# Three token blocks of x ahead of the first modulation panel, two behind it

## The edit

Only blocks 0, 1 and 2 of x are loaded ahead of panel 0; blocks 3 and 4 are loaded behind panel 0 and quarter 0 of `w_in`. Squares, root and norms are made in two groups, 0 to 2 and 3 to 4; the second group's squares stand on ACT behind `h_chunk(1)`, its norms on DVE between `mod_rows_out(1)` and `split_lo` of quarter 1. Scale, shift and split of blocks 3 and 4 have their own steps, one panel later: `rest_transposes` on PE, `rest_chunk` and `rest_lo` on DVE, `rest_hi` on ACT. `z_first(0)` now stands ahead of `mod_early(1)`, and two chunks' transposes stand inside that panel.

```diff
-            for b in range(TB):
+            for b in range(FIRST):            # FIRST = 3
+                x_rows_in(b)
...
             for n in range(MOD_EARLY):
                 early_panel(n)
                 ring_in(n)
+                if n == 0:
+                    for b in range(FIRST, TB):
+                        x_rows_in(b)
...
             def h_chunk(k):
-                nc.scalar.activation(hf_rows(k)[:, 0:L_LAT], ps[:, k % 2, :], ACT.Identity,
+                nc.scalar.activation(hf, ps[:, k % 2, 0:FIRST * P], ACT.Identity,
                                      bias=B1[:, 0, k:k + 1], scale=A1[:, 0, k:k + 1]).then_inc(S["hf_lat"], 1)
                 act.wait_ge(S["hf_lat"], k + 1)
+                nc.scalar.copy(hS[:, 0, k, 0:FIRST * P], hf).then_inc(S["hT_lat"], 1)
+
+            def rest_hi(k):
                 act.wait_ge(S["hf_ctx"], k + 1)
-                nc.scalar.copy(hS[:, 0, k, :], hf_rows(k)).then_inc(S["hT_lat"], 1)
+                nc.scalar.copy(hS[:, 0, k, FIRST * P:TOK], rest_rows(k)).then_inc(S["rest_hi"], 1)
             for r in range(4):
                 split_hi(("in", 0, r))
                 h_chunk(2 * r)
                 h_chunk(2 * r + 1)
+                if r == 0:
+                    block_roots(FIRST, TB)
+                else:
+                    rest_hi(2 * r - 2)
+                    rest_hi(2 * r - 1)
+            rest_hi(KC - 2)
+            rest_hi(KC - 1)
...
+            def rest_chunk(k):
+                dve.wait_ge(S["h_trc"], k // 2 + 1)
+                if k >= 2:
+                    dve.wait_ge(S["rest_lo"], k - 1)
+                for c in range(2):
+                    o = (2 * (k % 2) + c) * P
+                    ins = ts(rest_rows(k)[:, c * P:(c + 1) * P], ps[:, 2, o:o + P], A1[:, c, k:k + 1], B1[:, c, k:k + 1], ALU.mult, ALU.add)
+                ins.then_inc(S["hf_ctx"], 1)
...
             for n in range(1, MOD_EARLY):
                 mod_rows_out(n)
-                h_lo(2 * n - 1)
+                if n == 1:
+                    block_norms(1, FIRST, TB)
                 split_lo(("in", 0, n))
                 mod_columns(n)
-                h_ctx(2 * n)
+                rest_chunk(2 * n - 2)
+                rest_chunk(2 * n - 1)
                 h_lo(2 * n)
-                h_ctx(2 * n + 1)
-            h_lo(KC - 1)
+                rest_lo(2 * n - 2)
+                h_lo(2 * n + 1)
+                rest_lo(2 * n - 1)
...
             mod_early(0)
-            ctx_transposes(0)
             h_transposes(0)
             h_transposes(1)
             mod_cols(0)
...
-            mod_early(1)
             pe.wait_ge(S["lam_cp"], 2)
             z_first(0)
-            mod_cols(1)
+            mod_early(1, range(KC - 2))
             h_transposes(2)
             h_transposes(3)
+            mod_early(1, range(KC - 2, KC))
             z_first(1)
+            mod_cols(1)
+            rest_transposes(0)
             mod_early(2)
```

More of the change, by code:

```diff
@@ L150, in build @@
             "hi lo cond_rows rows_tr cols_ready zero_pads bmod_in hf_lat hf_ctx cat_hi cat_lo xT_lo aT_lo consts rms1 xn_ready "
-            "lam_prod lam_mm lam_cp lam_exp "
+            "lam_cp lam_exp rest_hi rest_lo "
             "mod_q mod_ev mod_sum mod_row col_mm a1_ready modst0 modst1 modout0 modout1 h_tr h_trc hT_lat hT_ctx "
@@ L211, in build, with rest_rows @@
         vrow = work[0:23, P:2 * P]
+        def rest_rows(k):
+            return work[:, 2 * TOK + 256 * (k % 2):2 * TOK + 256 * (k % 2 + 1)]
         def early_slot(j):
@@ L237, in build @@
         CONV_BANK = 6
+        FIRST = 3
         WO_BANK = (6, 6, 6, 0, 2)
@@ L674, in split_hi, with block_roots @@
                 nc.scalar.copy(spl[:, (4 * n + r) % SPLIT, 0, 0:m], raw[:, q % RAW, 0:m]).then_inc(S["hi"], 1)
[L676 to L682, removed]
+            def block_roots(lo, hi):
+                for b in range(lo, hi):
+                    act.wait_ge(x_in[b], 16)
+                    link(nc.scalar.activation(junk, x[:, b, :], ACT.Square, accum_out=ssq[:, b:b + 1]))
+                nc.scalar.activation(rt[:, lo:hi], ssq[:, lo:hi], ACT.Sqrt, bias=epsc, scale=1.0 / D).then_inc(S["rms1"], 1)
+            block_roots(0, FIRST)
             def h_chunk(k):
+                hf = work[:, TOK * (k % 2):TOK * (k % 2) + FIRST * P]
                 act.wait_ge(S["a1_ready"], k // 2 + 1)
@@ L1071, in _, with block_norms @@
             link(ts(subg, subg, 1.0 - LAM_INIT, None, ALU.mult))
[L1072 to L1077, removed]
+            tt(lamp, lamq[:, 0:1], lamq[:, 1:2], ALU.mult).then_inc(S["cols_ready"], 1)
+            def block_norms(n, lo, hi):
+                dve.wait_ge(S["rms1"], n + 1)
+                link(nc.vector.reciprocal(rstd[:, lo:hi], rt[:, lo:hi]))
+                for b in range(lo, hi):
+                    ts(x[:, b, :], x[:, b, :], rstd[:, b:b + 1], None, ALU.mult).then_inc(S["xn_ready"], 1)
+            block_norms(0, 0, FIRST)
             def split_lo(item):
@@ L1102, in mod_columns, with rest_lo @@
                 ts(col(183), epsc, 1.0, None, ALU.mult).then_inc(S["a1_ready"], 1)
[L1104 to L1113, removed]
             def h_lo(k):
                 dve.wait_ge(S["hT_lat"], k + 1)
-                tt(hS[:, 1, k, :], hf_rows(k), hS[:, 0, k, :].bitcast(F32), ALU.subtract).then_inc(S["hT_ctx"], 1)
+                hf = work[:, TOK * (k % 2):TOK * (k % 2) + FIRST * P]
+                tt(hS[:, 1, k, 0:FIRST * P], hf, hS[:, 0, k, 0:FIRST * P].bitcast(F32), ALU.subtract).then_inc(S["hT_ctx"], 1)
+            def rest_chunk(k):
[6 more added lines that the diff above has]
+                ins.then_inc(S["hf_ctx"], 1)
+            def rest_lo(k):
+                dve.wait_ge(S["rest_hi"], k + 1)
+                tt(hS[:, 1, k, FIRST * P:TOK], rest_rows(k), hS[:, 0, k, FIRST * P:TOK].bitcast(F32), ALU.subtract).then_inc(S["rest_lo"], 1)
             dve.wait_ge(S["bmod_in"], 16)
@@ L1121, in _ @@
             mod_columns(0)
-            h_ctx(0)
-            h_ctx(1)
             h_lo(0)
-            dve.wait_ge(S["lam_mm"], 1)
+            dve.wait_ge(S["rows_tr"], 3)
             nc.vector.tensor_copy(lamw[:, 0:1], ps[:, 6, 0:1]).then_inc(S["lam_cp"], 1)
             nc.vector.tensor_copy(lamw[:, 1:2], ps[:, 3, 0:1]).then_inc(S["lam_cp"], 1)
+            h_lo(1)
             for n in range(1, MOD_EARLY):
                 mod_rows_out(n)
-                h_lo(2 * n - 1)
+                if n == 1:
+                    block_norms(1, FIRST, TB)
                 split_lo(("in", 0, n))
                 mod_columns(n)
-                h_ctx(2 * n)
+                rest_chunk(2 * n - 2)
+                rest_chunk(2 * n - 1)
                 h_lo(2 * n)
-                h_ctx(2 * n + 1)
-            h_lo(KC - 1)
+                rest_lo(2 * n - 2)
+                h_lo(2 * n + 1)
+                rest_lo(2 * n - 1)
+            rest_chunk(KC - 2)
+            rest_chunk(KC - 1)
+            rest_lo(KC - 2)
+            rest_lo(KC - 1)
             split_lo(SPLITS[2][0])
@@ L1615, in _, with mod_early @@
             PASSES = ((0, 0), (0, 1), (1, 0))
-            def mod_early(n):
+            def mod_early(n, ks=range(KC)):
                 if n >= 2:
                     pe.wait_ge(S["a1_ready"], n - 1)
-                for k in range(KC):
+                for k in ks:
                     j = 4 * n + k // 2
@@ L1715, in _ @@
             h_transposes(7)
+            rest_transposes(2)
             z_first(5)
             z_first(6)
+            rest_transposes(3)
             z_first(7)
@@ L1742, in z_rows @@
                 for k in range(KC):
+                    if g in (FIRST, FIRST + 1):
+                        pe.wait_ge(S["rest_lo"], k + 1)
                     part_ready(n, k)
```

30 lines of the change are left out of this document (15 added, 15 removed).

## The program it belongs to

```python
def layer(x, mod, p, lam, lam_init, rope, ctx_kv):
    shift1, scale1, gate1, shift2, scale2, gate2 = mod     # SiLU(cond) @ w_mod + b_mod, in 6 parts
    h = rmsnorm(x, p['g_pre1']) * (1 + scale1) + shift1
    out, k, v = token_mixer(h, p, lam, lam_init, rope, ctx_kv)   # z = h @ w_in -> q, k, v, conv columns
    x = x + gate1 * rmsnorm(out, p['g_post1'])
    h = rmsnorm(x, p['g_pre2']) * (1 + scale2) + shift2
    x = x + gate2 * rmsnorm(hier_moe(h, p), p['g_post2'])
    return x, k, v
```

## Baseline

| | before |
|---|---|
| median of 3 executions | 679.32 us |
| the profiled execution, its own time | 680.02 us |
| span of its profile | 678.2 us |
| PE busy | 650.2 us, 96% of the span |
| DVE busy, ACT busy | 504.1 us, 414.4 us |
| mean granted PE clock | 0.987 |
| first matmul of a panel | 12.4 us |
| first `z_first` | 24.1 us |
| first `z_rows` | 50.9 us |

### Profiler output for the unedited kernel

How to read it: one execution, slowest core, us unless ns; L and a number is a source line. 1 busy time by engine, 2 the same in 40 slices (tenths; PEclk the granted TensorE clock), 3 DMA queues, 4 the chain that set the end, 5 groups by cost and what they waited for, 6 DMA issues and landing times.

```text
span 678.2 us, 10840 instructions
## 1 busy us (share of the span) xinstructions
PE 650.2 (96%) x3498; PEld 527.2 (78%) x3498; DVE 504.1 (74%) x736; ACT 414.4 (61%) x625; POOL 93.9 (14%) x153
## 2 busy tenths in 40 slices
PE   2999999999999999999989899999999999999993
PEld 0577767889999987778859688888888888888871
DVE  2666567666436478765578999898999989899986
ACT  5552122244535459874445678888888888888863
POOL 2032000075000000000011210000000000270251
PEclk9999999999999999999979999999999999999997
DMA  9965778549321243006797999999999999999886
GB/s 324 386 239 179 265 240 254 150 149 354 95 94 43 83 155 125 1 1 233 270 334 265 352 375 418 421 419 420 421 419 413 401 420 421 416 399 374 315 300 155
DMA packets 77146, 188.15 MB, mean 277 GB/s; under 512 B 7823, under 2 KB 29380, under 8 KB 77108
## 3 DMA queue, kind: packets, MB, share of 16 engines
q1 hardware_dynamic: 65408, 153.11, 60.6%
q0 software_dynamic: 7392, 22.47, 9.9%
q10 hardware_dynamic: 4310, 12.10, 4.4%
HBM read 166.12 MB, written 21.53 MB: 277 GB/s over the span
## 4 chain that ended last, share of the span: by engine, by line
PE 82%; DVE 6%; DMA 4%; SPq 2%; issue 2%; ACT 2%; POOL 1%; ACTq 0%; DVEq 0%; POOLq 0%
PE ps L1976 22%; PE ps L1996 11%; PE ps L1745 10%; PE ps L1769 8%; PE ps L1801 7%; PE ps L1773 5%; PE ps L1844 2%; PE ps L1819 2%; PE ps L1678 2%; PE ps L1959 2%; SPq L385 2%; PE ps L1835 2%; PE ps L1643 1%; DMA raw_ring<-in_w_mod 1%; DMA catT_mem<-token_rows,token_lists 1%
## 5 line engine op out<-in xcount | busy, mean ns | idle before, releaser
L1976 PE MATMUL ps<-split_ring,split_rows 128*128 128x512 f32 x756 | 176.5, 392 | 1.6 <-DVE split_rows L1457 1.0
L1976 PEld LDWEIGHTS ps<-split_ring,split_rows 128*128 128x128 f32 x756 | 140.6, 188 | 31.3 <-DVE split_rows L1457 1.2
L1362 DVE TENSOR_TENSOR split_ring<-qkv_mem,split_ring 128x1024 fp32r<-128x1024 f32 x126 | 146.4, 1222 | 22.0 <-ACT split_ring L848 22.0
L848 ACT CAST split_ring<-qkv_mem 128x1024 fp32r<-128x1024 f32 x126 | 123.2, 1052 | 12.2 <-ACT catT_mem L971 9.3
L1996 PE MATMUL ps<-split_ring,split_rows 128*128 128x512 f32 x360 | 86.4, 395 | 0.0
L1769 PE MATMUL ps<-split_rows,split_ring 128*128 128x384 f32 x288 | 85.6, 345 | 0.2
L1996 PEld LDWEIGHTS ps<-split_ring,split_rows 128*128 128x128 f32 x360 | 66.6, 188 | 13.7
L1773 PE MATMUL ps<-split_rows,split_ring 128*128 128x256 f32 x288 | 76.9, 280 | 0.0
L1362 DVE TENSOR_TENSOR split_ring<-raw_ring,split_ring 128x1024 fp32r<-128x1024 f32 x64 | 74.2, 1221 | 0.0
L1745 PE MATMUL ps<-split_ring,split_rows 128*128 128x512 f32 x288 | 68.0, 393 | 0.0
L848 ACT CAST split_ring<-raw_ring 128x1024 fp32r<-128x1024 f32 x64 | 62.4, 1046 | 1.9 <-DMA raw_ring<-in_w_exp_up 1.9
(11 more groups left out here) (346 smaller groups left out, 917.0 us busy)
## 6 DMA issues: line engine op xcount, KB each, us to landing
qkv_mem<-in_w_exp_gate SPq DMA_DIRECT2D x64, 512.0 KB, 7.5
qkv_mem<-in_w_exp_up SPq DMA_DIRECT2D x60, 512.0 KB, 6.4
raw_ring<-in_w_exp_down SPq DMA_DIRECT2D x60, 512.0 KB, 7.3
raw_ring<-in_w_mod SPq DMA_DIRECT2D x28, 512.0 KB, 5.0
qkv_mem<-in_w_mod SPq DMA_DIRECT2D x32, 256.0 KB, 7.0
expert_rows<-catT_mem ACTq DMA_DIRECT2D x14, 512.0 KB, 6.6
expert_rows<-work POOLq DMA_DIRECT2D x26, 256.0 KB, 6.3
raw_ring<-in_w_in SPq DMA_DIRECT2D x12, 512.0 KB, 6.1
```

Source lines behind the costliest of these rows:

```text
L848: nc.scalar.copy(moe_split(tile, j, r, 0), moe_raw(tile, j, r)).then_inc(S["hi"], 1)
L1362: tt(moe_split(tile, j, r, 1), moe_raw(tile, j, r), moe_split(tile, j, r, 0).bitcast(F32), ALU.subtract).then_inc(S["lo"], 1)
L1976: ins = mm(ps[:, j, :], xS[:, s, k, :], moe_split(tile, j, k // 2, m)[:, (k % 2) * N:(k % 2 + 1) * N], start=(k == 0 and s + m == 0), stop ...
```

## Timing with the edit

New time over old: 1.0039, so close to no change.

The changed kernel takes 681.8 us (median of 22 executions, 677.87 to 686.55) against 678.76 us for the kernel before, measured beside it. One of the 22 executions of the kernel before took 933.92 us. The ratio is 1.0039, 95% interval 1.0023 to 1.0055: 2.65 us slower, 1.6 to 3.7. It is slower, clear of the noise, and by less than the 1% set as the bound. The profiled execution took 683.21 us, 3.2 us more than that of before.

A forecast was written before the change was run, and what follows sets the result against it. The load queue was taken to bound the time up to panel 0, PE the rest. 0.5 us at full speed plus 1.7 by the clock made 2.2 us slower: 679.3 + 2.2 = 681.5 us, range 677.6 to 683.9.

The forecast's parts named there:

- Loads: Load queue ahead of panel 0: two blocks fewer, so its last quarter lands 2.8 us earlier, at 13.55; panel 1 no earlier.
- Panel 0 to `z_first(0)`: DVE and ACT steps behind panel 0: PE can start `z_first(0)` at 20.1 us instead of 24.09.
- The gap: PE ahead of `z_first(0)`: out of work from 17.6 to 20.1 us, an idle stretch of 2.5 us.
- The later holes: PE waits for DVE ahead of `z_first(2)`, 0.65 us, and for ACT and DVE ahead of `mod_cols(2)`, 0.6 us.
- DVE's way: DVE's steps from panel 1's end at 25.1 us to the input of `z_first(2)` at 31.1, 0.6 allowed for reciprocal and handing over.
- The clock: PE behind the 2.5 us gap: `z_first(0)` and part of panel 1 at the lower level for 4 us, 1.7 us lost.
- The step that bounded it: Time at the lower level behind the new gap: between 0 and 9 us, nearest row 6 us at the start, 4 taken.
- the late gap: PE stops 2.19 us at 345.13; granted clock falls to 0.50, back 9 us after PE resumes; used as evidence.
- The factor of 1.75: PE at the lower level: a matmul takes 1061/605 = 1.75 times as long, so 4 us hold 2.3 us of work.
- The rival in which the clock stays up: PE keeps its speed behind the new gap, leaving only 0.5 us lost: 679.8 us; chance 0.25.
- Sum: Start of `z_rows(3)`: 0.5 us later at full speed plus 1.7 by the clock, together 2.2 us slower.
- the prediction's last sign: Timeline behind 60 us, engines' order unchanged: time lost or won there would show the prediction wrong.

The follow-up runs named there:

- experiment 4: The kernel of experiment 3 with two matmuls of unused result filling the gap ahead of panel 1: ratio 1.0002 to the kernel before.
- second trace: The changed kernel and the kernel before, each unaltered and profiled once more: 680.59 and 681.55 us, one execution each.
- experiment 1: The changed kernel with three matmuls of unused result filling PE's gap ahead of `z_first(0)`: ratio 0.9993 to the kernel before, 678.04 us.
- experiment 8: The kernel of experiment 1 with panel 1 in one piece, the transposes of chunks 2 and 3 ahead of it: ratio 0.9952 to the kernel before, 676.12 us.
- experiment 6: The kernel before with two matmuls of unused result in PE's gap at 345 us, between the last late modulation panels: ratio 1.0000.
- experiment 3: The changed kernel with panel 1 whole ahead of `z_first(0)` again: ratio 1.0037 to the kernel before.
- experiment 2: The changed kernel with the old order of loads, all five blocks of x ahead of panel 0: ratio 1.0062 to the kernel before.
- experiment 5: The kernel before with `z_first(0)` ahead of panel 1 and nothing else changed: ratio 1.0062.

## Looking back

### Why the prediction was right, point by point

- **Loads.** 2.8 us forecast, 3.16 measured (16.34 to 13.18) in the first pair of traces. Over all of them panel 0's last weights load at 12.54 to 13.66 us in the eight traces with the new loads and at 15.92 to 16.37 in the six with the old, 2.9 us apart in the mean. Panel 1's last quarter lands at 22.9 us in experiment 4, against 23.11 before: hardly earlier, as said.
- **Panel 0 to `z_first(0)`.** Forecast 20.1 us, measured 19.22, and 19.80 in the second trace. The step "panel 0's last quarter takes 1.92 us, as it does now" was the wrong one: in the changed kernel's trace the clock came up within the panel and the quarter took 1.3 us. In the second trace it did not, and that one is the nearer.
- **The gap.** Forecast 2.5 us, measured 2.42 and 2.23. The core of the prediction stands.
- **The later holes.** Forecast 0.65 and 0.6 us, measured 0.27 and 0.36. In the first, the items of DVE's way add up to 6.4 us, not to the 6.0 that 25.1 to 31.1 makes, so by its own terms that hole was 1.0 us. Measured, DVE's way behind panel 1 took 5.76 us (27.34 to 33.10), so the 0.6 us for handing over was what was too much, and PE's way took 5.49 us instead of 5.35.
- **Panel 1 cut in two.** A term that the sum lacked. It counted all of PE's work as unchanged, because the matmuls were; but a panel (eight matmuls, sixteen records) takes 1.92 us in one piece, and 1.91 + 1.05 us as twelve records and four. Experiments 1 and 8 price it at 1.0 us. The holes were overrated by 0.6 us and the front by 0.9 (0.3 in the second trace), so the sum hid it.
- **The clock.** Forecast: the lower level for 4 us of work, 1.7 us lost. Measured: from the first matmul behind the gap (19.22) to the rise (24.1) 4.9 us, and 1.9 us lost on the nine matmuls alone (4.1 against 2.2); with the first piece of panel 1 (2.27 against 1.91) 2.3 us. In the second trace it was 5.8 us and 2.7. The step that bounded it, by the start of the kernel and the late gap, gave the right level and a duration 0.9 to 1.8 us short. The factor of 1.75, taken from the records of single matmuls, was low as well: the nine took 1.9 times as long. And the late gap was weaker proof than it looked, as experiment 6 shows; what proves the cause at the start is experiment 1. The rival in which the clock stays up is ruled out for the changed kernel by both its traces, and experiment 1 shows what it would have been worth: ratio 0.9993 instead of 1.0039. The Trainium skill's advice in "TensorE: Matmul & The Clock Gate", "Why this matters for your kernels", which asks to avoid only longer gaps, is not enough here: gaps of 2.42, 2.23, 2.75 and 2.81 us each led to the lower level, and so did one of 1.82.
- **Sum.** Forecast 2.2 us later at `z_rows`, measured 1.9 and 3.0 us in the two traces (52.75 and 53.80 against 50.85 and 50.75), and 2.65 us in the ratio of times. The time forecast, 681.5 us, is 0.3 below the median. So the mechanism, a gap and the clock behind it, was right, and that the number came this close was partly luck: the panel's missing 1.0 us and the clock's 0.6 to 1.0 us too little stood against the holes and the front, rated too high. Behind `z_rows` the shift is kept as far as the last modulation panels, at 344 to 351 us (2.65 us in the first pair of traces, the 0.8 of `mod_group(3)` among them; 3.3 in the second). Behind that the pairs drift apart, to +3.2 and -1.0 us at the end of the span, in parts where the order is unchanged. By the letter of the prediction's last sign such a difference behind 60 us spoke against it; the spread over the fourteen traces there is larger than what the change does, so a single pair can't decide it.

### What to carry to other kernels

An engine that gets its first input earlier gains only what its next input lets it keep: look what filled the time between two inputs, and what the new order puts there. In this kernel a gap of 2.2 to 2.8 us on PE cost another 1.5 to 2.7 us behind it, through the clock, where dense matmuls followed, and next to nothing where PE then waited for loads (experiment 3). Where it couldn't be closed with work, matmuls of no use in it gave the time back. When a group of overlapping matmuls is cut into pieces, count each piece by its own measured duration, not by its share: three quarters of a panel took 1.91 us, the whole 1.92.

### What the runs showed of the hardware

- The clock fell in or behind gaps on PE of 1.82 to 2.81 us, each with light work (transposes, products of two columns and one) ahead of it, and read 0.50 for 6.8 us in the changed kernel's two traces and 3.4 us in experiments 2, 3 and 5, matmuls following the gap. In the kernel before, a stretch of transposes and two-column products without a gap, 18.2 to 20.9 us and 17.4 to 19.9 us in its two traces, left it at 2.4 GHz: the panel behind it runs at 605 ns.
- A matmul of 128 x 512 in the split format is recorded with 628 ns at the lower level and 396 at the upper, a ratio of 1.6; nine of them in a row take 4.1 and 2.2 us, a ratio of 1.9. A panel's quarter (four records) takes 1.92 and 1.05 us.
- A granted clock of 1.00 during the first panel is not to be trusted: it reads 1.00 in all fourteen traces, and yet the median matmul of that panel takes 939 to 1061 ns instead of 605, but for the kernel before with nine fillings ahead, where it is 714. In the kernel before all sixteen are slow, up to 18.3 us.
- In the router's part the clock fell under matmuls of 20 columns with no gap at all (344.7 us in experiment 6, 343.3 and 346.4 in the second traces). From the start of `z_rows` to the start of the experts' matmuls the fourteen traces take 311.3 to 316.0 us; from there to the end of the span, 312.0 to 316.9. Neither part alone makes the spread of single executions.
